# SwiGLU blocks as two passes over all tokens, the hidden rows stored in DRAM between them, and the down projection as seven Strassen products on pairs of token blocks

## What was changed

The down weights leave the ring's plan. A SwiGLU sub-layer first does gate and up for all 8 tiles, two tiles interleaved, and stores the hidden rows (bf16) in DRAM. It then walks 16 pairs of token blocks: the hidden rows of a pair are loaded back (22x256 to a partition), VectorE forms five sums of quarter blocks (128x1408 each), TensorE does seven products of 11 steps of 128x512, and ScalarE (three copies), GpSimd (two operations) and VectorE (four) put the seven together before the norm. GpSimd makes the seven combinations of the down weights, once per sub-layer and 128-row step (7 x 128x512 each, 11 sets), out of a stage of f32 weights that its queue loads. The ring is counted in cells of 512 columns (136 cells); the last three hidden buffers, the stage and the sets have rooms in it.

```diff
-NSLOT = 37
+CELL = 512
+NCELL = 34 * 4
+SETF = FC // 2
+SET = 7
+STAGE = 2
+NPAIR = NBLK // 2
...
 def ffn_units(l, w):
-    return [("gu", w, l, f, g) for f in range(FC) for g in (0, 1)] + [("dn", w, l, f) for f in range(FC)]
+    return [("gu", w, l, f, g) for f in range(FC) for g in (0, 1)]
...
+    def ffn(i, l, k, stage):
+        w(stage, ffn_units(l, k))
+        room(("stg", i), stage + 1, STAGE * 8)
+        room(("hid", i, 0), stage + 1, FC // 2)
+        plan.extend(("q", (i, j), stage + 1) for j in range(SETF))
+        room(("hid", i, 1), stage + 1, FC // 2)
+        room(("hid", i, 2), stage + 1, FC // 2)
...
     def ffn(i, l, w, nxt, quiet):
+        for s in range(NT // 2):
+            t = 2 * s
+            lag = 0 if s else FIRST_LAG if i == 0 else LAG
+            for f in range(FC + lag):
+                if f < FC:
+                    gate_up(i, l, w, t, f)
...
+                if f >= lag:
+                    gate_up(i, l, w, t + 1, f - lag)
+                if t + 2 == NT and f == FC - 4:
+                    need_unit(("hid", i, 0))
+                    add("sum", i, 0)
+                tick()
+        for j in range(SETF):
+            need_unit((i, j))
+        for j in range(3):
+            need_unit(("hid", i, j))
+        done(("stg", i))
+        add("sum", i, 1)
+        stage[0] += 1
+        for p in range(NPAIR):
+            end = p == NPAIR - 1
+            pace[0] = 1 if p >= NPAIR - 3 else 3
+            add("dq", i, p)
+            if p >= NPAIR - 3:
+                done(("hid", i, p % 3))
+            if end:
+                for j in range(SETF):
+                    done((i, j))
                 nxt()
+            tick(not (quiet and end))
+            if 1 <= p < NPAIR - 1:
+                for n in range(2):
+                    add("xl", "res", i, 2 * p + 2 + n)
+            if p + 3 < NPAIR:
+                add("hl", i, p + 3)
+            add("fix", i, p)
+            add("post", i, 2 * p)
+            if p + 2 < NPAIR:
+                add("sum", i, p + 2)
+            add("post", i, 2 * p + 1)
+            for n in range(2):
+                later(1, "tail", i, 2 * p + n)
...
-        def down(i, t, n, f0, f1):
+        def down(i, p):
+            q = C.dq[i, p]
+            b0, b1 = pair_of(("dq", i, p, 0)), pair_of(("dq", i, p, 1))
+            h = hp[i, p % 3]
+            s = hsum[p % 2]
+            products = ((W5, s[:, S5], 0, b0 + 1, True), (W4, h[:, SETF:, P:], 0, b1, True), (W1, s[:, S1], 1, b0, True),
+                        (W3, h[:, :SETF, :P], 0, b0 + 1, False), (W2, s[:, S2], 2, b1, False),
+                        (W7, s[:, S7], 3, b0, False), (W6, s[:, S6], 4, b1 + 1, True))
+            for n, (wk, lhs, summed, bank, begin) in enumerate(products):
+                if n == 0:
+                    banks_free(("dq", i, p, 0))
+                elif n == 1:
+                    banks_free(("dq", i, p, 1))
+                    pe.wait_ge(s_hld[p % 3], C.hload[i, p])
+                if n in (0, 2, 4, 5, 6):
+                    pe.wait_ge(S["hsum"], 5 * (C.sums[i, p] - 1) + 1 + summed)
+                if n in (3, 4, 5):
+                    pe.wait_ge(S["dmc"], 3 * (q - 1) + n - 2)
+                for j in range(SETF):
+                    if p == 0 and n == 0:
+                        pe.wait_ge(S["qw"], SET * C.sets[i, j])
+                    ins = pe.matmul(psum[:, bank], lhs[:, j], weight_set(i, j)[:, wk], start=begin and j == 0, stop=j == SETF - 1,
+                                    skip_group_check=True)
...
+            elif k == "dq":
...
+                act.activation(m5[p % 2], psum[:, b0 + 1], AF.Copy).then_inc(S["dmc"], 1)
+                act.wait_ge(S["dm"], 7 * (q - 1) + 2)
+                act.activation(m4[p % 2], psum[:, b1], AF.Copy).then_inc(S["dmc"], 1)
+                act.wait_ge(S["dm"], 7 * (q - 1) + 3)
+                act.activation(m1[p % 2], psum[:, b0], AF.Copy).then_inc(S["dmc"], 1)
...
+                a11, a12, a21, a22 = h[:, :SETF, :P], h[:, SETF:, :P], h[:, :SETF, P:], h[:, SETF:, P:]
+                dve.tensor_tensor(out=o[:, S5], in0=a11, in1=a12, op=ALU.add).then_inc(S["hsum"], 1)
+                dve.tensor_tensor(out=o[:, S1], in0=a11, in1=a22, op=ALU.add).then_inc(S["hsum"], 1)
+                dve.tensor_tensor(out=o[:, S2], in0=a21, in1=a22, op=ALU.add).then_inc(S["hsum"], 1)
+                dve.tensor_tensor(out=o[:, S7], in0=a12, in1=a22, op=ALU.subtract).then_inc(S["hsum"], 1)
+                dve.tensor_tensor(out=o[:, S6], in0=a21, in1=a11, op=ALU.subtract).then_inc(S["hsum"], 1)
+            elif k == "fix":
...
+                dve.tensor_tensor(out=psum[:, b0], in0=psum[:, b0], in1=m5[p % 2], op=ALU.add).then_inc(S["fix"], 1)
...
+                dve.tensor_tensor(out=m1[p % 2], in0=psum[:, b0 + 1], in1=m1[p % 2], op=ALU.add).then_inc(S["fix"], 1)
...
+                dve.tensor_tensor(out=m1[p % 2], in0=m1[p % 2], in1=psum[:, b1], op=ALU.subtract).then_inc(S["fix"], 1)
...
+                dve.tensor_tensor(out=psum[:, b1 + 1], in0=psum[:, b1 + 1], in1=m1[p % 2], op=ALU.add).then_inc(S["fix"], 1)
...
+        def combine(ent):
+            i, j = ent["name"]
+            if j == 0:
+                for k in range(STAGE):
+                    load_stage(i, k)
+            for o in ent["before"]:
+                for name, n in C.left(o):
+                    pool.wait_ge(S[name], n)
...
+            pool.tensor_copy(out=o[:, W5], in_=w[:, 1, 1]).then_inc(S["qw"], 1)
+            pool.tensor_tensor(out=o[:, W4], in0=w[:, 1, 0], in1=w[:, 0, 0], op=ALU.subtract).then_inc(S["qw"], 1)
+            pool.tensor_tensor(out=o[:, W1], in0=w[:, 0, 0], in1=w[:, 1, 1], op=ALU.add).then_inc(S["qw"], 1)
+            pool.tensor_tensor(out=o[:, W3], in0=w[:, 0, 1], in1=w[:, 1, 1], op=ALU.subtract).then_inc(S["qw"], 1)
+            pool.tensor_copy(out=o[:, W2], in_=w[:, 0, 0]).then_inc(S["qw"], 1)
+            pool.tensor_tensor(out=o[:, W7], in0=w[:, 1, 0], in1=w[:, 1, 1], op=ALU.add).then_inc(S["qw"], 1)
+            pool.tensor_tensor(out=o[:, W6], in0=w[:, 0, 0], in1=w[:, 0, 1], op=ALU.add).then_inc(S["qw"], 1)
...
+            elif k == "dq":
...
+                pool.tensor_tensor(out=m5[p % 2], in0=m4[p % 2], in1=m5[p % 2], op=ALU.subtract).then_inc(S["sv"], 1)
...
+                pool.tensor_tensor(out=m1[p % 2], in0=m1[p % 2], in1=m5[p % 2], op=ALU.add).then_inc(S["sv"], 1)
...
+        def load_hidden(i, p):
+            if p < 3:
+                room_free(("hid", i, p))
+            else:
+                sp.wait_ge(S["dm"], 7 * C.dq[i, p - 3] - 3)
+                sp.wait_ge(S["hsum"], 5 * C.sums[i, p - 3])
+            hidden_stored(sp, i, p // 2)
+            sp.dma_start(out=hp[i, p % 3], in_=hid_d[p // 2, p % 2]).then_inc(s_hld[p % 3], 16)
+
+        def store_hidden(i, t, f):
+            b, n = C.hidden[i, t, f // 2]
+            sp.wait_ge(S["hh"], C.gu[i, t, f])
+            sp.dma_start(out=hid_d[t, :, :, f - 1:f + 1].rearrange("h p f t -> p h f t"), in_=hs[b]).then_inc(s_hst[b], 16)
```

More of the change, by code:

```diff
@@ L78, in w, with room @@
         plan.extend(("w", tuple(units[i:i + 2]), stage) for i in range(0, len(units), 2))
[L80 to L97, removed]
+    def room(name, stage, cells):
+        plan.append(("s", name, stage, cells))
+    def ffn(i, l, k, stage):
[5 more added lines that the diff above has]
+        room(("hid", i, 2), stage + 1, FC // 2)
+    ffn(0, 0, 1, 0)
+    w(2, conv_units())
+    ffn(2, 0, 2, 3)
+    w(5, ple_units(0))
+    room("p0", 5, 16)
+    for t in range(NPX):
+        room(("px", 0, t), 5, 8)
+    ffn(4, 1, 1, 6)
+    w(8, reta_units())
+    room("a0", 8, 4 * SCRA0)
+    room("a", 8, 4 * SCRA)
+    room("b", 9, 4 * SCRB)
+    w(9, retb_units())
+    ffn(6, 1, 2, 10)
+    w(12, ple_units(1))
+    room("p1", 12, 16)
+    for t in range(NPX):
+        room(("px", 1, t), 12, 8)
     return plan
@@ L106, in __init__ @@
         self.room = {}
-        occupant = [None] * NSLOT
-        loads = [0] * NSLOT
+        self.set = {}
+        occupant = [None] * NCELL
         pos = wi = 0
         for e in weight_plan():
[L111 to L114, removed]
+            n = 4 if e[0] == "w" else SET if e[0] == "q" else e[3]
+            if pos % NCELL + n > NCELL:
+                pos += NCELL - pos % NCELL
+            s = pos % NCELL
             before = []
@@ L122, in __init__ @@
                 ent["src"] = wi
+                ent["sem"] = wi % NLOAD
+                ent["landed"] = 16 * (wi // NLOAD + 1)
                 wi += 1
-                loads[s] += 1
-                ent["landed"] = 16 * loads[s]
                 for j, u in enumerate(e[1]):
-                    self.unit[u] = (ent, (2 * s + j) * UNIT)
+                    self.unit[u] = (ent, s * CELL + j * UNIT)
+            elif e[0] == "q":
+                ent["src"] = len(self.set)
+                self.set[e[1]] = ent
             else:
@@ L199, in flush, with gate_up @@
             tick(False)
```

(120 more changed lines are left out.)

241 lines of the change are left out of this document (139 added, 102 removed).

## What the kernel has to compute

```python
D_MODEL = 1024; BATCH = 8; SEQ = 4096; DEPTH = 2; D_FF = 2816; D_PLE = 256

def rmsnorm(x, g):
    y = x * lax.rsqrt(jnp.mean(x * x, axis=-1, keepdims=True) + NORM_EPS)
    return y * g

def swiglu(x, w_gate, w_up, w_down):
    return (jax.nn.silu(x @ w_gate) * (x @ w_up)) @ w_down

for i in range(DEPTH):
    g = norm_g[i]
    h = swiglu(rmsnorm(x, g[FFN1_PRE]), ffn1_w_gate[i], ffn1_w_up[i], ffn1_w_down[i])
    x = x + 0.5 * rmsnorm(h, g[FFN1_POST])
    xn = rmsnorm(x, g[MIX_PRE])
    h = short_conv_mixer(xn, ...) if i % 2 == 0 else retention_mixer(xn, ...)
    x = x + rmsnorm(h, g[MIX_POST])
    h = swiglu(rmsnorm(x, g[FFN2_PRE]), ffn2_w_gate[i], ffn2_w_up[i], ffn2_w_down[i])
    x = x + 0.5 * rmsnorm(h, g[FFN2_POST])
    gate = jax.nn.sigmoid(rmsnorm(x, g[PLE_PRE]) @ ple_w_gate[i])
    e = (p[i] @ ple_w_proj[i]) * gate
    x = x + rmsnorm(e, g[PLE_POST])
```

## The kernel as it stood

| | |
|---|---|
| time, three runs | 5497.27, 5746.05, 6475.45 us |
| profiled execution: span of the slowest core | 5488.4 us (cores: 5478.4 to 5488.4) |
| mean granted TensorE clock of the cores | 0.997 to 0.999 of full speed |
| PE (TensorE matmul) | 5396.1 us, 98% of the span, 24767 instructions recorded |
| PEld (weight loads) | 2460.2 us, 45%, 25272 |
| DVE (VectorE) | 2220.6 us, 40% |
| ACT (ScalarE) | 1601.3 us, 29% |
| POOL (GpSimd) | 728.3 us, 13% |
| DMA | 589.36 MB, mean 107 GB/s; 373.64 MB read, 216.01 MB written |

### One profiled run, no edit

The page is one execution under the profiler, slowest core; times in us unless marked ns, Lnnn a source line. Parts: engine busy times, 40 slices in busy tenths (PEclk is TensorE's granted clock), DMA queues, the critical chain, the costliest instruction groups (busy, mean ns, idle before and its releaser), DMA issues.

```text
span 5488.4 us, 76248 instructions; the slowest of 8 cores (5478.4 to 5488.4 us)
## 1 busy us (share of the span) xinstructions
PE 5396.1 (98%) x24767; PEld 2460.2 (45%) x25272; DVE 2220.6 (40%) x2690; ACT 1601.3 (29%) x2701; POOL 728.3 (13%) x1483
## 2 busy tenths in 40 slices
PE   8999999999999999989999999999999999999999
PEld 3444444444444444434444444444444444444444
DVE  2333233677322222382322223777744422222228
ACT  2222222333211112251211122666633322111124
POOL 1100001111100000161100001111211110000003
PEclk9999999999999999999999999999999999999999
DMA  9332225566431122698311125222577662111158
GB/s 184 101 94 81 87 81 117 137 148 148 110 79 47 48 62 63 143 279 175 100 47 54 58 73 114 70 72 66 104 179 184 179 131 77 64 47 50 61 117 265
DMA packets 557417, 589.36 MB, mean 107 GB/s; under 512 B 407664, under 2 KB 424048, under 8 KB 557040
## 3 DMA queue, kind: packets, MB, share of 16 engines
q1 hardware_dynamic: 527360, 480.60, 29.8%
q0 software_dynamic: 29680, 103.85, 12.2%
HBM read 373.64 MB, written 216.01 MB: 107 GB/s over the span
## 4 chain that ended last, share of the span: by engine, by line
PE 93%; DMA 2%; SPq 1%; issue 1%; DVE 1%; ACT 1%; POOL 0%; POOLq 0%; DVEq 0%; ACTq 0%
PE ps L837 43%; PE ps L851 21%; PE ps L873 6%; PE ps L1065 4%; PE ps L977 4%; PE ps L1052 4%; PE ps L970 4%; PE ps L912 2%; PE ps L886 2%; PE ps L1028 1%; PE ps L1037 1%; SPq L1628 1%; DMA wring<-wpk 1%; DMA xs<-xb 1%; PE ps L1039 0%
## 5 line engine op out<-in xcount | busy, mean ns | idle before, releaser
L837 PE MATMUL ps<-scr,wring 128*128 128x512 bf16 x10347 | 2281.3, 380 | 20.1 <-DMA scr<-xn 5.0
L837 PEld LDWEIGHTS ps<-scr,wring 128*128 128x128 bf16 x10560 | 1033.8, 98 | 1259.4 <-issue 18.4
L851 PE MATMUL ps<-wring,scr 128*128 128x512 bf16 x5392 | 1188.1, 379 | 6.0
L1357 DVE TENSOR_TENSOR scr<-scr,ps 128x512 bf16<-128x512 f32 x688 | 472.1, 687 | 1621.5 <-PE ps L837 1599.2
L1187 ACT ACTIVATE scr<-ps 128x512 f32<-128x512 f32 x704 | 419.2, 596 | 1772.0 <-PE ps L837 1743.9
L851 PEld LDWEIGHTS ps<-wring,scr 128*128 128x128 bf16 x5504 | 538.6, 98 | 649.5 <-issue 0.8
L1471 POOL TENSOR_SCALAR stat<-stat 128x1 f32<-128x1 f32 x512 | 181.0, 354 | 4089.3 <-ACT junky L1207 2945.4
L1293 DVE SCALAR_TENSOR_TENSOR ps<-ps,stat,gr 128x1024 f32<-128x1024 f32 x192 | 248.2, 1293 | 854.0 <-POOL stat L1474 854.0
L1284 DVE SCALAR_TENSOR_TENSOR xo<-xb,stat,gr 128x1024 bf16<-128x1024 f32 x256 | 328.6, 1283 | 355.0 <-POOL stat L1474 338.6
L1207 ACT ACTIVATE junky<-ps 128x1024 bf16<-128x1024 f32 x192 | 196.5, 1023 | 913.8 <-PE ps L851 645.0
L1121 ACT ACTIVATE junkx<-xb 128x1024 bf16<-128x1024 f32 x256 | 269.5, 1053 | 522.8 <-DVE xb L1297 512.8
(11 more groups left out here) (81 smaller groups left out, 3222.8 us busy)
## 6 DMA issues: line engine op xcount, KB each, us to landing
xs<-xb SPq DMA_DIRECT2D x224, 512.0 KB, 3.1
xb<-xs SPq DMA_DIRECT2D x224, 512.0 KB, 7.1
wring<-wpk POOLq DMA_DIRECT2D x190, 512.0 KB, 12.4
xn<-xo SPq DMA_DIRECT2D x248, 256.0 KB, 2.3
xb<-x SPq DMA_DIRECT2D x64, 512.0 KB, 5.7
os<-wring SPq DMA_DIRECT2D x32, 512.0 KB, 3.0
y<-xb SPq DMA_DIRECT2D x32, 512.0 KB, 5.1
gr<-norm_g SPq DMA_DIRECT2D x16, 512.0 KB, 8.7
```

What stands on the lines that cost most here:

```text
L837: ins = pe.matmul(psum[:, b + g], wt[:, k * P:(k + 1) * P], xt[:, k], start=k == 0, stop=k == KC - 1)
L851: ins = pe.matmul(psum[:, b + hf], hidden(i, t, f)[:, n * P:(n + 1) * P], wt[:, hf * 512:(hf + 1) * 512], start=f == 0, stop=f == FC - 1)
L1357: dve.tensor_tensor(out=hidden(*s[1:]), in0=sg[c % 2], in1=psum[:, b + 1], op=ALU.mult).then_inc(S["hh"], 1)
```

## A guess before measuring

TensorE was taken to bound the kernel, with VectorE keeping up: 152 us of matmuls saved less 52 us given back at sub-layer ends is 100 us off 5497, so 5397 us, range 5350 to 5480.

## Timing with the edit

The edit cost 2.9% of the run time.

The changed kernel takes 5654 us (5655.35 and 5654.25) against 5496 us for the kernel before (5493.98 to 5497.85): ratio 1.029, 95% interval 1.0268 to 1.0312. It is 2.9% slower, where 1.8% faster was forecast. Executions in which the cores of a die ran at a lower granted clock are left out of the times here, and where the profiled execution is one of them, as that of the changed kernel is, a core of the other die is read. What follows is core 0: span 5631.5 us, clock 0.973, against core 0 of the kernel before, 5484.9 us and 0.997.

What follows compares the result with a forecast made beforehand.

Steps and rivals of the forecast that it cites:

- The matmuls saved: Four down projections: seven products instead of eight cut 5632 matmuls to 4928, 704 x 0.216 = 152 us off TensorE.
- The sums on VectorE: Down pass: five bf16 sums at half the f32 time, 4 us, VectorE 14.4 us a pair; given 3 in 4.
- The strongest way to a slower kernel: Down pass: f32-rate sums and in-order waits make a pair 19 us, about 5550 us; slower by over 2% given 0.08.
- The passages: Sub-layer ends: later weight loads and late requests for rows and tiles give back 52 us in all.
- The wait before the gated embeddings: Entry of both gated embeddings: rows and tiles asked for only after the last tails, 14 us twice.
- the late request: Before each gated embedding: rows and tiles asked for only after the last tails, estimated at 14 us twice.

## Looking back

### Why the prediction was wrong

The forecast was 5397 us (5350 to 5480); the kernel took 5654.

**The main cause.** The changed kernel is slower because at the passages between sub-layers TensorE waits for transfers that stand beside or behind bursts of weight loads. Against 152 us of matmuls saved, 299 us were newly lost, and about 210 of these are such waits and TensorE's slow restart behind them: 68, 20 and 21 in the gate-up passes of the last three SwiGLUs, 71 before the gated embeddings and 30 at retention's entry. Of the last 30, 7.3 came through GpSimd, which spent 4.96 us on issuing eight weight loads while VectorE waited for a norm factor from it. The strongest proof is the largest of them. At the start of the third SwiGLU a transposed load of 512 rows took 65.3 us beside 17 weight loads and two of the down weights, and TensorE stood still for 66.4 us; with those weight loads paced so that seven stood around it, and nothing else changed, it took 27.3 us, TensorE waited 27.5, and the kernel took 5614 us instead of 5654. Asked for 14 us earlier, ahead of the burst, the same load took 6.5 us, and the next one took 65.8. For the other passages the cause is read from the trace; no run paced the loads there.

**The matmuls saved: right.** Seven products instead of eight take 704 matmuls away, and at 0.216 us each that is 152 us. With the five sums put ahead of the two norms on VectorE a down pass took 266.1 us, 1232 matmuls at full rate, so the saving is real and lies on the bounding engine.

**The sums on VectorE: right in the size of one, missed in the pair.** I took half of the f32 rate for the bf16 sums, 4 us for five, and 14.4 us for VectorE in a pair of 16.6. Alone a sum started every 0.80 us, as taken. (The Trainium skill, "VectorE: DVE Perf Modes", Mode 2×_1P, says that two-source operations on 16-bit operands run at two elements a cycle; the trace agrees: 1408 elements in 0.80 us, where the f32 forms, with 0.54 us for 512 elements more, would need about 1.6.) But a pair took 17.86 us, with VectorE 85% busy, because it works in order: 0.80 and 1.31 us of waits for GpSimd's norm factors, and sums stretched to 1.95 us while GpSimd did its own two-input operations. (The Trainium skill, "GPSIMD Engine Reference", section Specifications, says that GpSimd's SBUF interfaces are shared with VectorE, with contention against VectorE's instructions of two SBUF inputs; the trace agrees, with 1.95 us against 0.88.) That is 15 us in each of four passes, 60 in all. Putting the sums ahead of the norms took it away without taking any work away. The strongest way to a slower kernel that I named was a VectorE that needs 19 us for a pair, about 154 us in all, for sums at the f32 rate; the sums were fast, and VectorE was neither that large a loss nor the main one.

**The passages: the step that failed.** I gave 52 us for the waits at the ends of the sub-layers, and all that was lost outside the down passes was 239 us (299 less 60). The wait before the gated embeddings was forecast as 14 us twice and measured 38.6 and 32.0. I had priced the late request (12 to 13 us, as measured) and not the transfer, which held SyncE's queue for 22.5 and 17.3 us beside four 1 MB input loads, and not for 5. The second tile's transposed load in the last three SwiGLUs, 109 us in all, was not in my sum: I looked at which weights would be ahead and not at which small transfers had come to be needed within 14 us of a sub-layer's start. For retention I gave 8 us, it cost 30; for the convolution 10, it cost 2.6; for the four passages from gate-up to down 6, and TensorE did not wait there. At the very start another 19 us went because the stores of hidden rows, which the kernel before does not have, landed after up to 28 us beside the first weights and held VectorE's buffers.

**Why the kernel before did not pay this.** It has such bursts too, 29 weight loads in 17 us at the start of its third SwiGLU, and the same slow transposes beside the input loads (29.7 us for four). It asks for them long before they are needed. SyncE's queue, core 0 of the kernel before:

```profile
2206.89 29.70 SPq L1640 DMA_TRANSPOSE wring<-xn  x4
...
2371.96 10.46 SPq L1628 DMA_TRANSPOSE wring<-xn  x1
```

The first row is the embeddings' rows, 89 us before the embedding starts at 2295.8; the second is the second tile of the third SwiGLU, 95 us before that SwiGLU starts at 2467.3, into a room of its own. In the changed kernel the down weight sets and hidden buffers hold 110 of 136 cells until the last product, and the separate room for the early tile is gone. What had been hidden by 90 us of slack was now needed at once. The order of the tiles counts as well: in the second and fourth SwiGLUs the kernel before began the second tile 114 us after the first (1498.1 against 1384.1), and the changed kernel, which interleaves two tiles, begins it four steps of 16 matmuls after the first, 13.8 us. Starting it later was not tried.

**Mending one passage at a time gives little.** Asking for the second tile's rows earlier gave 37 us of the 95 expected, and letting the embeddings' input loads wait for the first transposed load gave 12 of 42, since the next transfer met the burst instead. These two together with the reordered VectorE gave 63 us at best, and with the weight loads of the third SwiGLU paced as well 94 (5560 us, with a second execution at 5580), still 1.4% over the kernel before. The earlier request even made a wait: in the fourth SwiGLU of that last kernel it met weight loads, took 40.7 us instead of 18.2, and TensorE waited 44.1. What remains is mostly bursts that were not paced; whether pacing them all brings the kernel under the kernel before was not tried.

### What to carry to other kernels

When a change fills the buffer that prefetches, count not only whether the weights still arrive but which small transfers then fall due at the same moment as everything that the buffer lets go, and price them by the slowest the trace shows beside a burst, not by the median. Pace the release of a ring, or ask for the small transfers ahead of it; moving just one of them passes the wait to the next in the in-order queue, and a request moved earlier can itself land in the burst. For an engine that is 85% busy and walks a fixed order, sum its waits for others as well as its work, and put independent work where it waits.

### What the runs showed of the hardware that was not expected

- A transposed load of 512 rows by 1024 columns kept SyncE's queue for 5 to 8 us with little beside it, 27.3 us with seven 1 MB weight loads around it, 31.3 with eight, and 65.3 with 19 loads. Nothing behind it in that queue was issued meanwhile. The number of loads alone does not set it: with the same four weight loads and two loads of the down weights around it, it took 25.9 us on one core and 50.1 on another of the same execution.
- VectorE's bf16 sum of two SBUF operands of 1408 elements took 0.88 us, and up to 1.95 us while GpSimd added two SBUF operands of its own.
- After a long wait TensorE's first matmuls ran slow: the granted clock was 0.50 in the last 60 of the 66 us of the longest wait and in the first 4 us after it, 1.00 from 6 us after it, and the first 170 matmuls after it took 39.26 us, where 36.7 is full rate. In the first down pass the granted clock of cores 0 and 1 was 0.88 to 0.90 in stretches of 8 us with no wait recorded. It was 1.00 there on cores 2 and 3, and on core 0 of two kernels with the same order on VectorE (0.81 at its lowest on cores 0 and 1, for some 5 us at a time). Why it fell stays open.
